# The third k-slice's first load moved from SyncE's queue to ScalarE's, behind the sixth early product

## The chip, the cores and the metric

One core of one Trainium2 chip runs the whole program. The metric is the device time of one execution in microseconds, taken as the median of several runs. A profiled execution gives the trace from which all rows below are read; its times are microseconds from the start of the span.

## The reference

A decoder trunk of two layers over 256 tokens with 1024 features, in float32:

```
for l in range(2):
    x = x + 0.5 * swiglu_ffn(rmsnorm(x), w_ffn1_in, w_ffn1_out)      # 1024 -> 2 x 2816 -> 1024
    u = rmsnorm(x);  q, k, v, g, p, c, gates = split(u @ w_in)
    y_ret, y_pool, y_conv = retention(q, k, v, g), pool(p), conv(c)
    x = x + (gated sum of the three) @ w_out
    x = x + 0.5 * swiglu_ffn(rmsnorm(x), w_ffn2_in, w_ffn2_out)
return rmsnorm(x)
```

The change concerns only the first product of the first layer: x (256 x 1024), scaled by the norm's gain, times the first 512 columns of `w_ffn1_in`. Its contraction runs over 1024 features, which are eight k-slices of 128.

## The kernel before

Every float32 product is made of three fp32r products: each operand is split into a high part (a cast on ScalarE) and a low part (a subtraction on VectorE), and TensorE adds high x high, low x high and high x low in one PSUM accumulator. All weights lie in DRAM in the order of use and come in by SyncE's queue, in halves of 1 MB, into a ring of seven buffers `raw`; ScalarE's `cast` makes `w_hi` and VectorE's `sub` makes `w_lo`.

The opening has a layout of its own. DRAM tensor `first` holds, for each of the eight k-slices, 256 columns of the transposed x and 512 columns of weights, together 3072 bytes a partition; the first slice also holds the gain. `load_step(e, k)` begins the transfer of slice k on the queue of engine e, and the transfer increments `first_landed[k]`. SyncE begins all eight in order, then eight quarters of halves of the second block (L760), then one half of x (L763) and the stream of the ring (L773). No instruction on SyncE waits before these.

ScalarE starts with loading its activation table (L810). Then, in program order, it casts the weights of slice 0 (`cast_first`, L828), and for each slice k from 1 makes `xT_hi` (`first_x_high`, L832) and casts the weights; each waits for `first_landed[k]`. VectorE makes `xT_hi` of slice 0 (L1264), and for every slice `xT_lo` (L1270) and `w_lo` (L1257), behind ScalarE. The counting semaphores keep the slices in order 0 to 7.

TensorE begins with `keep_busy(9)` (L690): nine bf16 products of constants, 128 x 512, into a PSUM buffer that nobody reads, while the first slice is under way. These are the "early products". Then `first_blocks` (L454 to L481) takes the slices in order, for each slice two products of L467, two of L472 and two of L476 (one for each half of the tokens). It waits for `w_hi` (`first_hi`), `xT_lo` and `w_lo` of the slice before the products that use them.

What sets the order is thus the program order on each engine and the counting semaphores; there is no planner. ScalarE has other transfers of its own much later: `par` (L935) and `ident` (L937) at about 47 us, and half of each output at the end (L1226).

Of the kernel before, what the change touches and what calls it, by code (L numbers as in the profile page):

```python
# [15 lines left out]
P = 128  # L16
# [4 lines left out]
KT = D // P  # L21
# [8 lines left out]
NB = 512  # L30
# [16 lines left out]
HALF_AT = 2048  # L47
HALF = P * HALF_AT
STEP = S + NB
FIRST_SIZE = KT + KT * STEP  # L50

W_IN_BLOCK = {M_A: 5, M_B: 6, M_Q: 0, M_K: 1, M_V: 2, M_G: 3, M_P: 4, M_GATE_POOL: 9,
# [57 lines left out]
def trunk(nc, x_in, positions, weights_in, gate_bias, pool_scale, norm_final, params, ident_in,  # L110
          inv_freq_in, decay_in, band_in, first_in, out):
    with ExitStack() as ctx:
# [3 lines left out]
        def sem(name):  # L116
            return ctx.enter_context(nc.semaphore(name))
# [43 lines left out]
        def place(name, shape, dt=F32):  # L161
# [11 lines left out]

        first = nc.alloc_sbuf_tensor_at("first", [P, FIRST_SIZE], F32,
                                        offset=end[0] - 4 * FIRST_SIZE)
        silu_at = end[0]
# [54 lines left out]
        ret = ctx.enter_context(nc.psum_tensor("ret", [P, T, NB], F32))  # L231
# [79 lines left out]
        setup_act = sem("setup_act")  # L311
        end_meansq_ready = sem("end_meansq_ready")
        end_summed = sem("end_summed")
        end_eps_added = sem("end_eps_added")
        end_totalled = sem("end_totalled")
        end_rs_ready = sem("end_rs_ready")
# [27 lines left out]
        def columns(n):  # L344
            return slice(n * NB, (n + 1) * NB)
# [4 lines left out]
        def first_x(k):  # L350
            return first[:, KT + k * STEP:KT + k * STEP + S]

        def first_weights(i):
            if i < KT:
                return first[:, KT + i * STEP + S:KT + (i + 1) * STEP]
            return raw[:, i // 4, columns(i % 4)]
# [12 lines left out]
        def size(hf):  # L369
            return HALF_SIZE[hf // 2 % CHUNKS]  # L370
# [25 lines left out]
        def load_step(e, k):  # L396

            a, b = (KT + k * STEP if k else 0), KT + (k + 1) * STEP
            e.dma_start(first[:, a:b], first_in[P * a:P * b].rearrange("(p n) -> p n", p=P)
                        ).then_inc(first_landed[k], 16)  # L400
# [4 lines left out]
        def _(pe):  # L405
# [280 lines left out]
            def keep_busy(n):  # L686

                one = nc.const_aps.tensor(1.0, (P, 1), BF16)
                for _ in range(n):
                    nc.tensor.matmul(ret[:, 0, :], one.broadcast_to([P, P]),  # L690
                                     one.broadcast_to([P, NB]), start=True, stop=True)

            keep_busy(9)
            for l in range(L):
                ffn(l, 0, (l, 1))
# [4 lines left out]
        def _(sp):  # L700
# [52 lines left out]
            def half_in(hf):  # L753
                return weights_in[hf * HALF:(hf + 1) * HALF].rearrange("(p n) -> p n", p=P)

            for k in range(KT):
                load_step(sp, k)
            for i in range(KT, QUARTERS):
                s = columns(i % 4)
# [7 lines left out]
            for hf in range(FIRST, ALL_HALVES):  # L767
# [4 lines left out]
                n = size(hf)  # L772
# [35 lines left out]
        @block.scalar  # L808
        def _(act):
            nc.scalar.preload_act_table_set("silu_and_others")  # L810

            def cast(hf):
                if hf >= ALL_HALVES:
                    return
                n = size(hf)
                act.wait_ge(raw_landed[hf % RAWS], 16 * loads(hf))
                if hf // 2 % CHUNKS == M_POOL:
                    act.wait_ge(pool_scaled, 2 * (hf // HALVES) + hf % 2 + 1)
                if hf >= HIGHS:
                    wait_half_used(act, hf - HIGHS)  # L820
                nc.scalar.copy(w_hi[:, hf % HIGHS, 0:n], raw[:, hf % RAWS, 0:n]  # L821
                               ).then_inc(hi_split, 1)
# [1165 lines left out]
```

## Time and profile before

| | us |
|---|---|
| median of three runs | 1126.44 |
| lowest and highest | 1126.33, 1127.19 |
| the profiled execution | 1126.32 |
| its span | 1124.5 |
| TensorE busy in the span | 1116.8 |
| VectorE busy | 801.8 |
| ScalarE busy | 649.3 |

The span runs from the first to the last instruction in the trace; the profiled execution's own time is 1.8 us longer. "Busy" counts neither semaphore waits nor the issuing of DMAs. Engines are named PE (TensorE products), PEld (TensorE weight loads), DVE (VectorE), ACT (ScalarE), POOL (GpSimd) and SP (SyncE); a q behind the name is the engine's sequencer, which issues DMAs.

### The profile page before, as it was taken

To read this page: it belongs to the slowest core of one execution; us is meant where nothing else is said; L and a number is where in the kernel's file an instruction comes from. 1 tells how busy PE (TensorE), PEld (TensorE's weight loads), DVE (VectorE), ACT (ScalarE), POOL (GpSimd) and SP (SyncE) were. 2 spreads that over 40 slices of the span, in tenths; PEclk is the share of its full clock that TensorE was granted. 3 is DMA by queue.
4 is the path that set the end of the run, shared out by engine and by line. 5 is a ranking of instruction groups with operands and counts; after the bars stand their busy time and mean duration, and the time that the engine had idled before them with its cause. 6 is when DMAs were issued, how large, how long until landed. Compare 5 with 4: busy or idle time off the path is not lost.

```text
span 1124.5 us, 13052 instructions
## 1 busy us (share of the span) xinstructions
PE 1116.8 (99%) x5005; PEld 924.0 (82%) x5005; DVE 801.8 (71%) x986; ACT 649.3 (58%) x742; POOL 39.0 (3%) x67
## 2 busy tenths in 40 slices
PE   9999999999999999999999999999999999999998
PEld 6888888888888888888888888888888888888886
DVE  6756566899998875655476655378999987665553
ACT  7755546664647765554475554376637477756441
POOL 0000000000200100000000000000002001000000
PEclk9999999999999999999999999999999999999999
DMA  9986665863756686656597666467638667866541
GB/s 362 325 257 207 217 237 180 264 205 128 266 201 195 212 291 210 210 200 224 147 313 235 210 201 227 170 219 246 199 122 275 230 193 230 268 218 224 159 187 38
DMA packets 129710, 244.65 MB, mean 218 GB/s; under 512 B 98912, under 2 KB 99296, under 8 KB 105072
## 3 DMA queue, kind: packets, MB, share of 16 engines
q1 hardware_dynamic: 127296, 237.01, 63.7%
q0 software_dynamic: 1648, 6.06, 1.5%
q8 instruction: 39, 0.64, 0.2%
q10 hardware_dynamic: 704, 0.75, 0.2%
q14 instruction: 23, 0.19, 0.0%
HBM read 219.16 MB, written 1.05 MB: 196 GB/s over the span
## 4 chain that ended last, share of the span: by engine, by line
PE 96%; DVE 1%; DMA 1%; ACT 1%; issue 0%; POOL 0%; SPq 0%; POOLq 0%; DVEq 0%; ACTq 0%
PE acc L423 31%; PE acc L425 31%; PE acc L424 31%; DMA retT_planes<-ret_planes 1%; PE acc L467 1%; PE acc L472 1%; PE acc L476 1%; DMA first<-in_first 1%; DVE w_lo L1250 0%; PE tr L610 0%; PE tr L517 0%; ACT w_hi L821 0%; PE tr L602 0%; PE ret L622 0%; PE ret L624 0%
## 5 line engine op out<-in xcount | busy, mean ns | idle before, releaser
L1250 DVE TENSOR_TENSOR w_lo<-raw,w_hi 128x2048 fp32r<-128x2048 f32 (+2 forms) x204 | 445.4, 2213 | 84.2 <-ACT w_hi L821 83.9
L821 ACT CAST w_hi<-raw 128x2048 fp32r<-128x2048 f32 (+2 forms) x204 | 375.2, 1849 | 216.1 <-PE acc L425 207.2
L423 PE MATMUL acc<-w_hi,xT_hi 128*128 128x512 f32 x1152 | 450.9, 391 | 0.2 <-DVE w_lo L1250 0.2
L425 PE MATMUL acc<-w_hi,xT_lo 128*128 128x512 f32 x1152 | 448.4, 389 | 0.0
L424 PE MATMUL acc<-w_lo,xT_hi 128*128 128x512 f32 x1152 | 448.3, 389 | 0.0
L425 PEld LDWEIGHTS acc<-w_hi,xT_lo 128*128 128x128 f32 x1152 | 216.2, 188 | 45.5
L423 PEld LDWEIGHTS acc<-w_hi,xT_hi 128*128 128x128 f32 x1152 | 216.3, 188 | 45.3 <-DVE w_lo L1250 0.9
L424 PEld LDWEIGHTS acc<-w_lo,xT_hi 128*128 128x128 f32 x1152 | 216.3, 188 | 43.9
L1333 DVE SCALAR_TENSOR_TENSOR h<-acc,rs,silu_gate 128x256 f32<-128x256 f32 x88 | 42.5, 483 | 153.8 <-ACT silu_gate L888 153.5
L424 PE MATMUL acc<-w_lo,hT_hi 128*128 128x512 f32 x348 | 135.4, 389 | 0.0
L423 PE MATMUL acc<-w_hi,hT_hi 128*128 128x512 f32 x348 | 135.4, 389 | 0.0
L425 PE MATMUL acc<-w_hi,hT_lo 128*128 128x512 f32 x348 | 135.4, 389 | 0.0
L888 ACT ACTIVATE silu_gate<-acc,rs 128x256 f32<-128x256 f32 x88 | 41.7, 474 | 106.2 <-PE acc L425 103.9
L1483 DVE SCALAR_TENSOR_TENSOR y<-uT,par,y 128x256 f32<-128x256 f32 x240 | 97.5, 484 | 0.0
L425 PEld LDWEIGHTS acc<-w_hi,hT_lo 128*128 128x128 f32 x348 | 65.3, 188 | 13.7
L424 PEld LDWEIGHTS acc<-w_lo,hT_hi 128*128 128x128 f32 x348 | 65.3, 188 | 13.7
L423 PEld LDWEIGHTS acc<-w_hi,hT_hi 128*128 128x128 f32 x348 | 65.3, 188 | 13.4
L873 ACT COPY h_planes<-h 128x512 uint16<-128x512 uint16 x88 | 50.4, 620 | 8.9 <-DVE h L1333 8.9
L1316 DVE COPY hT_whole<-hT_planes 128x1024 uint16<-128x1024 uint16 x44 | 33.4, 758 | 7.8 <-DMA hT_planes<-h_planes 7.7
L855 ACT ACTIVATE xT_hi<-hT_whole,par 128x128 fp32r<-128x128 f32 x80 | 25.6, 390 | 15.1 <-DVE hT_whole L1295 14.8
L1304 DVE SCALAR_TENSOR_TENSOR xT_lo<-hT_whole,par,xT_hi 128x128 fp32r<-128x128 f32 x80 | 22.8, 346 | 13.6 <-ACT xT_hi L855 13.5
L1322 DVE TENSOR_TENSOR hT_lo<-hT_whole,hT_hi 128x512 fp32r<-128x512 f32 x44 | 30.3, 689 | 0.0
(146 smaller groups left out, 638.2 us busy)
## 6 DMA issues: line engine op xcount, KB each, us to landing
raw<-in_weights SPq DMA_DIRECT2D x192, 1024.0 KB, 5.0
raw<-in_weights SPq DMA_DIRECT2D x8, 512.0 KB, 3.5
raw<-in_weights SPq DMA_DIRECT2D x12, 256.0 KB, 7.9
bias<-in_gate_bias POOLq DMA_DIRECT2D x6, 512.0 KB, 6.6
first<-in_first SPq DMA_DIRECT2D x7, 384.0 KB, 6.6
x<-in_x SPq DMA_DIRECT2D x2, 512.0 KB, 12.2
scale_row<-in_pool_scale POOLq DMA_DIRECT2D x2, 512.0 KB, 7.0
hT_planes<-h_planes SPq DMA_TRANSPOSE x54, 3.0
```

What stands on the lines that cost most here:

```text
L423: nc.tensor.matmul(o, a_hi, b_hi, start=first, stop=False)
L424: nc.tensor.matmul(o, a_hi, b_lo, start=False, stop=False)
L425: return nc.tensor.matmul(o, a_lo, b_hi, start=False, stop=last)
L821: nc.scalar.copy(w_hi[:, hf % HIGHS, 0:n], raw[:, hf % RAWS, 0:n]).then_inc(hi_split, 1)
L855: nc.scalar.activation(xT_hi[:, k, tokens(t)], x_whole[:, i, :], ACT.Copy, scale=gain(l, norm, k)).then_inc(x_hi_ready, 1)
L873: nc.scalar.copy(h_planes[:, :, :, t, :], h[:, t, :].bitcast(U16).rearrange("p (k n a) -> p a k n", k=2, a=2)).then_inc(h_split, 1)
L888: nc.scalar.activation(silu_gate[:, t, :], acc[:, t, IN_BANK[g], 0:256], ACT.Silu, scale=rs[:, t:t + 1]).then_inc(silu_ready, 1)
L1250: nc.vector.tensor_tensor(w_lo[:, hf % RAWS, 0:n], raw[:, hf % RAWS, 0:n], w_hi[:, hf % HIGHS, 0:n].bitcast(F32), ALU.subtract).then_inc(l ...
L1316: nc.vector.tensor_copy(hT_whole[:].rearrange("p k n -> p (k n)").bitcast(U16) .rearrange("p (m a) -> p a m", a=2), hT_planes[:]).then_inc ...
L1322: nc.vector.tensor_tensor(hT_lo[:, 2 * b:2 * b + 2, :], hT_whole[:], hT_hi[:, 2 * b:2 * b + 2, :].bitcast(F32), ALU.subtract).then_inc(hT_ ...
L1333: nc.vector.scalar_tensor_tensor(h[:, t, :], acc[:, t, IN_BANK[g], 256:512], rs[:, t:t + 1], silu_gate[:, t, :], ALU.mult, ALU.mult).then_ ...
L1483: a = nc.vector.scalar_tensor_tensor(y[:, c, :], u, par[:, l, w:w + 1], y[:, c, :], ALU.mult, ALU.add)
```

## The change

The sixth of the nine early products increments a new semaphore `warmed`. ScalarE, behind its table load and ahead of all else, waits for it and then begins the transfer of slice 2 (the third) itself. SyncE begins the slices 0, 1, 3, 4, 5, 6, 7. Size, source, destination and semaphore of the transfer are the same.

```
+SIXTH = 5
...
+        warmed = sem("warmed")
...
             def keep_busy(n):
 
                 one = nc.const_aps.tensor(1.0, (P, 1), BF16)
-                for _ in range(n):
-                    nc.tensor.matmul(ret[:, 0, :], one.broadcast_to([P, P]),
-                                     one.broadcast_to([P, NB]), start=True, stop=True)
+                for i in range(n):
+                    mm = nc.tensor.matmul(ret[:, 0, :], one.broadcast_to([P, P]),
+                                          one.broadcast_to([P, NB]), start=True, stop=True)
+                    if i == SIXTH:
+                        mm.then_inc(warmed, 1)
...
-            for k in range(KT):
+            for k in (0, 1, 3, 4, 5, 6, 7):
                 load_step(sp, k)
...
         def _(act):
             nc.scalar.preload_act_table_set("silu_and_others")
+            act.wait_ge(warmed, 1)
+            load_step(act, 2)
```

## Rows read from the trace of the kernel before

**Rows 1.** The page: the span, and the chain that ended last, by engine and line.

```profile
span 1124.5 us, 13052 instructions
...
PE 96%; DVE 1%; DMA 1%; ACT 1%; issue 0%; POOL 0%; SPq 0%; POOLq 0%; DVEq 0%; ACTq 0%
PE acc L423 31%; PE acc L425 31%; PE acc L424 31%; DMA retT_planes<-ret_planes 1%; PE acc L467 1%; PE acc L472 1%; PE acc L476 1%; DMA first<-in_first 1%; DVE w_lo L1250 0%; PE tr L610 0%; PE tr L517 0%; ACT w_hi L821 0%; PE tr L602 0%; PE ret L622 0%; PE ret L624 0%
```

**Rows 2.** Waits of TensorE, whole span: us in total, times, longest; third also from 9 us.

```profile
PE acc L467 <- ACT w_hi L828: 1.2, 2, 0.7
PE ret L690 <- PEq L1981: 0.8, 1, 0.8
PE acc L423 <- DVE w_lo L1250: 0.2, 1, 0.2
```

**Rows 3.** Chain of waits from 0 to 8.5 us: start, us, what.

```profile
1.66 5.64 DMA first<-in_first
...
7.32 0.51 ACT xT_hi L832
7.83 0.52 ACT w_hi L828
...
8.39 0.50 PE acc L467
```

**Rows 4.** Instructions from 0 to 16 us: start, us, engine, line, count, idle before.

```profile
3.95 0.62 ACT L828 CAST w_hi<-first 128x512 fp32r<-128x512 f32 x1 [1.92 <-DMA first<-in_first]
...
4.71 0.70 PE L467 MATMUL acc<-w_hi,xT_hi 128*128 128x512 f32 x2 [0.51 <-ACT w_hi L828]
...
4.91 0.51 ACT L832 ACTIVATE xT_hi<-first 128x256 fp32r<-128x256 f32 x1 [0.34 <-DMA first<-in_first]
...
7.11 0.61 PE L476 MATMUL acc<-w_lo,xT_hi 128*128 128x512 f32 x2
...
8.32 0.51 ACT L832 ACTIVATE xT_hi<-first 128x256 fp32r<-128x256 f32 x1
```

**Rows 5.** TensorE's early products, in two short windows, same columns.

```profile
2.44 1.06 PE L690 MATMUL ret<-const-bfloat16-1.0 128*128 128x512 bf16 x2
...
3.60 0.60 PE L690 MATMUL ret<-const-bfloat16-1.0 128*128 128x512 bf16 x2
```

**Rows 6.** SyncE's issues: in time, line L399 (ns min/median/max), DMA list (KB, us to landing).

```profile
0.74 0.87 SPq L399 DMA_DIRECT2D first<-in_first  x2
...
L399 SPq DMA_DIRECT2D first<-in_first x8: 393/432/935, 0.7 to 4.0; - x8
...
first<-in_first SPq DMA_DIRECT2D x7, 384.0 KB, 6.6
```

**Rows 7.** ScalarE's own issues: ns min/median/max, and KB, us to landing.

```profile
L937 ACTq DMA_DIRECT2D ident<-in_ident x1: 481/481/481, 47.4 to 47.4; - x1
...
ident<-in_ident ACTq DMA_DIRECT2D x1, 64.0 KB, 7.5
...
out<-gates ACTq DMA_DIRECT2D x1, 256.0 KB, 2.5
```

**Rows 8.** Stretches: busy us of each engine, clock, DMA share, GB/s last.

```profile
0.00:1.75 1.75, 0.97 (x3) 0.43 (x4) 0.15 (x4) 1.00 (x1) 0.20 (x4) 1.00 0.00 0
...
0.00:4.35 4.35, 3.42 (x9) 1.12 (x9) 0.51 (x6) 1.68 (x2) 0.20 (x4) 1.00 0.59 185
...
0.00:4.50 4.50, 3.42 (x9) 1.12 (x9) 0.66 (x6) 1.83 (x2) 0.20 (x4) 1.00 0.60 189
...
0.00:5.10 5.10, 3.81 (x11) 1.50 (x12) 1.26 (x7) 2.09 (x3) 0.20 (x4) 1.00 0.64 201
...
0.00:5.80 5.80, 4.51 (x14) 2.06 (x15) 1.93 (x8) 2.79 (x4) 0.20 (x4) 1.00 0.70 205
...
0.00:7.30 7.30, 6.01 (x20) 3.30 (x21) 2.76 (x9) 2.92 (x4) 0.20 (x4) 1.00 0.73 225
...
7.00:9.00 2.00, 1.33 (x7) 0.77 (x6) 1.11 (x3) 1.68 (x4) 0.00 (x0) 1.00 1.03 403
```

## The prediction

> **What bounds the kernel now.** I read the page first. The chain that ended last is 96% TensorE; the rest of it is small, but one entry of it is the transfer that this change moves, `first<-in_first`, at 1% [rows 1]. The next view is what TensorE waited for, over the whole span and then from 9 us on. The reader is to see that nearly everything stands in the opening: 0.8 us until the first early product and 1.2 us in two waits for ScalarE's `w_hi`; after 9 us there is one wait of 0.2 us in 1115 us [rows 2]. So TensorE runs practically without a gap behind the opening, and what the opening gains or loses should come through to the end one for one, neither grown nor shrunk.
>
> The chain of the opening says which transfer counts. It runs through SyncE's third issue at 1.66 us, the 5.64 us until that slice has landed at 7.30, ScalarE's 0.51 us for `xT_hi` from 7.32, its cast of the weights from 7.83, and TensorE's first product of the third slice at 8.39 [rows 3]. From the landing to the product it is 8.39 - 7.32 = 1.07 us. The list of instructions in order of time shows the other side: TensorE ended the second slice at 7.11 + 0.61 = 7.72, so the gap before the third slice is 8.39 - 7.72 = 0.67 us; and ScalarE takes the fourth slice at 8.32 without any wait, so that one was in by then [rows 4]. The opening's only other gap behind the early products is 0.51 us before 4.71, for the first slice.
>
> **The change, part by part.** *The signal.* The sixth early product also increments a semaphore. The fifth and sixth together start at 2.44 and last 1.06 us, so the sixth ends at 3.50 [rows 5]. No instruction is added to TensorE. I cost this at nothing; what hides it is that the early products' results are used by nobody and three more of them follow.
>
> *ScalarE's wait and issue.* The wait stands behind the table load and ahead of everything else on ScalarE. Queued behind it is the cast of the first slice, for which VectorE and TensorE wait; it starts at 3.95 when that slice lands, and ScalarE is idle for the 1.92 us before [rows 4]. Its issue of `ident` took 0.48 us [rows 7], so it would be busy from 3.50 to 3.98: the cast is delayed by about 0.03 us. The longest issue of the same line on SyncE took 0.935 us [rows 6]; then the cast would start at 4.44, 0.5 us late. That would be hidden as long as the third slice is late anyway, since the first two slices can end 0.67 us later without touching 8.39. Cost: 0 to 0.5 us, taken as 0 because the third slice sets the time. The wait also means that the third slice starts at 3.50 and no longer at 1.66: 1.84 us later by issue.
>
> *SyncE's queue.* One issue of eight goes. The first comes at 0.74 and the third at 1.66 us, so one takes 0.46 us with its gap [rows 3, 6]. Slices 4 to 8, the eight quarters behind them, `x` and the next loads are all issued about 0.46 us earlier. Nobody waits for them now: ScalarE takes the fourth slice without a wait, and TensorE waits for `w_hi` twice, before slices 1 and 3 [rows 2, 4]. Earlier issues into a stream that already moves 403 GB/s [rows 8] gain nothing. Cost 0. They do however place more bytes ahead of or beside the third slice, which is the next item.
>
> *The third slice's landing* is the term that decides. A slice is 384 KB, 0.393 MB (the first has 4 KB more) [rows 6]. No trace row shows a big load on ScalarE's queue, so I bound it. The bytes moved up to a time are the mean rate of a stretch times its length. Slices 1 to 3 are 1.18 MB; 5.80 us x 205 GB/s = 1.189 MB, so their bytes were through at about 5.8 us and the signal came 1.5 us later. Slices 1 and 2 are 0.79 MB; 4.35 x 185 = 0.805, and their landing at 4.91 is 0.6 us later. I keep 0.6 to 1.5 us as the lag between bytes and landing [rows 3, 4, 8]. From the first issue to the first bytes it is 1.0 us (0.74 to 1.75, in which nothing moved) [rows 6, 8]. With 3.50 the new transfer can join at 4.5 us; by then 4.50 x 189 = 0.851 MB were through, that is slices 1 and 2 and a beginning of the next. From there on two queues have work. If they share evenly, the third slice is through when twice its bytes have moved: 0.851 + 0.786 = 1.637 MB, which at the old pace is 7.3 us (7.30 x 225 = 1.643) [rows 8]. With the lag: 7.9 to 8.8 us. If it joins 0.6 us later, at 5.1 us with 1.025 MB, it is 1.811 MB: 0.168 MB more than at 7.30, which 403 GB/s move in 0.4 us, so 7.7 us and a landing of 8.3 to 9.2. If the weak stretch of the old trace does not come back and the engines move 403 GB/s as from 7 to 9 us [rows 8], twice 0.393 MB take 1.95 us: 4.5 + 1.95 + 0.6 = 7.05, or 7.65 from 5.1. So the landing lies between 7.05 and 9.2 by sharing. The wider ends are from ScalarE's own rows: 2.5 us to landing for a 256 KB store beside little else, which with another 0.131 MB at 403 GB/s is 2.8, so 6.3 us; and 7.5 us for `ident`, only a sixth of the size but begun amid the 1024 KB loads, so 11.0 us [rows 7]. I take 7.9, a little below the middle of the sharing cases, since the weak stretch is more likely to be an accident of its time than a fixed pace.
>
> Then TensorE's third slice starts at 7.9 + 1.07 = 8.97, where it was 8.39: +0.58 us. By the two ends of sharing it is 8.12 (-0.27) and 10.27 (+1.88); by the widest ends 7.72 (-0.67, the gap gone; TensorE cannot be earlier than its own second slice) and 12.07 (+3.7). What is late next, if the gap goes: nothing, the fourth slice is needed 1.4 us later and will be landed.
>
> *Sum*: 0 + 0 + 0 + 0.58 = +0.6 us. The profiled execution took 1126.32 us, 1.8 us around a span of 1124.5; the median of the runs is 1126.44, 0.12 above it. I add the sum to the median: **1127.0 us**.
>
> [...]
>
> **The rivals.** *A, the gap goes.* The third slice gets through first, or the weak stretch was a hiccup of one queue that does not return. Landing at or before 7.72 - 1.07 = 6.65. Time -0.67: 1125.8 us. For it: most of the 5.64 us was not bytes. Against it: the issue is 1.84 us later, and at one in 0.46 us SyncE has by then issued slices 4 to 7.
>
> *B, the slower side: the third slice starves and TensorE falls back to its half clock.* [...] TensorE had been busy from its start at about 0.8 us [rows 2] to 3.5 us before the clock rose. Its gaps of 0.51 and 0.67 us did not lower the clock again [rows 4]. If the slice lands like `ident`, at 11.0 us, TensorE stands from 7.72 to 12.07, far longer than any gap that the trace proves harmless; that is +3.7 us, 1130.1 us, and if the clock falls and needs 2.7 us of work to come back as at the start, half of those, +1.35, are lost besides: 1131.5 us, which I take as its time. It decides from a landing of 9.6 us on (+2.3 us, over 0.2%), or from 8.2 if the clock falls as well. The two ends are the same mechanism: only the wait for this slice can feed it. Against it: `ident` met loads with rows of 8 KB, this slice meets rows of 3 KB.
>
> [...]
>
> *C, nothing moves.* The landing is at 7.3 again, within 0.3 us, because sharing and the lost hiccup cancel: 1126.4 us.
>
> **How the numbers follow.** My forecast (landing 7.6 to 9.2) has 0.53, C 0.24, A 0.16, B 0.07. The runs of before lie 1126.33 to 1127.19, and 0.2%, 2.25 us, is about what a measurement of this kernel can tell from no change. The forecast, C and A all stay within it, as all three gaps of the opening together (0.78 + 0.51 + 0.67) are 1.96 us; so faster by over 0.2% has 0.01, for what I do not see. B gives slower 0.07, and within 0.2% has 0.92. The range holds A at its lower end with the spread of the runs, 1125.6, and above the forecast the late end of sharing (+1.88) with a little of that spread, 1128.6; what is left out is B and half of the edges.
>
> **What would show it.** In the new trace: ScalarE's issue of `first` near 3.5 us and 0.45 us long, and its first cast still at 3.95 to 4.0; the landing of the third slice (the start of its `xT_hi` on ScalarE) between 7.6 and 9.2 us; TensorE's third slice 1.07 us after it; TensorE's waits behind 9 or 10 us still under 1 us in sum; products at 0.61 us a pair without a break. A landing before 7.0 proves A and my sharing wrong; pairs of products at double length in the opening prove B; a difference of the two times that is not the difference of the third slice's start proves the one-for-one rule wrong.

## The result and the profile after

| | before | changed |
|---|---|---|
| median, us | 1126.46 (6 runs) | 1132.06 (6 runs) |
| lowest and highest | 1125.99, 1127.19 | 1131.74, 1132.70 |
| profiled execution, and its span | 1126.32, 1124.5 | 1131.74, 1129.9 |

The ratio is 1.0054 with a 95% interval of 1.0043 to 1.0064: the change costs 5.6 us, 0.5%. I had forecast 1127.0 with a range up to 1128.6; the time came out 0.6 us above rival B's 1131.5, to which I had given 0.07.

The waits of TensorE over the whole span of the changed kernel (us in total, times, longest) are to be compared with [rows 2]. `L425` and `L469` are the lines 423 and 467 of before:

```profile
PE acc L469 <- ACT w_hi L834: 3.7, 1, 3.7
PE ret L692 <- PEq L1987: 0.8, 1, 0.8
PE acc L425 <- DVE w_lo L1256: 0.2, 1, 0.2
```

There is again nothing behind the opening but 0.2 us. The chain from 0 to 14 us (start, us, what) is to be compared with [rows 3]:

```profile
3.53 7.55 DMA first<-in_first
...
11.11 0.51 ACT xT_hi L838
...
12.18 0.73 PE acc L469 x2
```

ScalarE's issue takes place at 3.53 us, as forecast, but the slice lands only 7.55 us later, at 11.09, where it was 7.30. TensorE's third slice starts at 12.18 and not at 8.39: 3.79 us. The start is again 1.07 us behind the start of ScalarE's `xT_hi`.

The rest of the loss is the clock. The first fence has instructions from the list in order of time, the second rows of stretches (busy time per engine, granted clock third from the end, DMA share, GB/s), all of the changed kernel:

```profile
7.87 0.61 PE L478 MATMUL acc<-w_lo,xT_hi 128*128 128x512 f32 x2
...
13.37 1.05 PE L478 MATMUL acc<-w_lo,xT_hi 128*128 128x512 f32 x2
...
17.54 0.62 PE L478 MATMUL acc<-w_lo,xT_hi 128*128 128x512 f32 x2
```

```profile
12.00:14.00 2.00, 1.82 (x6) 1.49 (x7) 1.98 (x5) 2.00 (x6) 0.00 (x0) 0.76 1.05 402
14.00:16.00 2.00, 2.00 (x6) 1.52 (x6) 2.00 (x5) 2.00 (x5) 0.00 (x0) 0.50 1.04 393
16.00:18.00 2.00, 2.00 (x10) 1.62 (x9) 2.00 (x5) 2.00 (x5) 0.00 (x0) 0.89 1.08 422
```

TensorE stood 3.69 us, from the end of the second slice at 8.49 to 12.18. (The second slice ended at 8.49 and not at 7.72, because slice 0 came 0.18 us later and the products ran slowly for longer in this execution: the first slice's first pair took 1.19 us, where it was 0.70 in [rows 4], though the clock column reads 1.00 there. The wait for the third slice hides this.) Within a microsecond of its going on, its granted clock fell from 1.00 (12 to 13 us) to 0.50 (from about 13.1 to 16.4 us), and a pair of products took 1.05 us where it takes 0.61 at 1.00. The loss is the missing part of the clock times the stretch: 2 x (0.24 + 0.50 + 0.11) = 1.70 us. Together 3.79 + 1.70 = 5.49 us, and the spans differ by 5.4, so these two parts account for the whole loss.

What the transfer waited for is seen in the DMA queues. These are rows of three stretches of the changed kernel, 3.5 to 7.6, 7.6 to 8 and 8 to 11 us (queue: packets, MB, share of the engines); q1 is SyncE's queue, q10 ScalarE's:

```profile
q1 hardware_dynamic: 482, 1.32, 94.5%
...
q1 hardware_dynamic: 53, 0.14, 84.5%
q10 hardware_dynamic: 8, 0.02, 16.5%
...
q1 hardware_dynamic: 314, 0.84, 71.4%
q10 hardware_dynamic: 136, 0.37, 31.3%
```

For 4.1 us after its issue not one byte moved on ScalarE's queue, while SyncE's moved 1.32 MB. Only then did the two queues move side by side, and not evenly: 0.84 MB against 0.37 from 8 to 11 us. SyncE's queue had moved 1.79 MB up to 7.6 us, which is less than the 2.36 MB of the six slices ahead; so the wait did not last until all of them were through. The list of issues shows beside what the slice landed: SyncE's issue at 3.08 us (slice 6, the sixth in the order of issue), ScalarE's at 3.53, and SyncE's at 3.55 (KB, us to landing, each from a window inside the issue; the two last overlap):

```profile
first<-in_first SPq DMA_DIRECT2D x1, 384.0 KB, 8.0
...
first<-in_first ACTq DMA_DIRECT2D x1, 384.0 KB, 7.6
first<-in_first SPq DMA_DIRECT2D x1, 384.0 KB, 8.5
```

Slice 6 landed at 11.1, slice 2 at 11.1, slice 7 at 12.05. In the kernel before, the seventh issue, also at 3.55, landed 7.6 us later, at 11.15. The slice landed when the seventh transfer of before had landed, and seventh is what it was by time of issue. It did not pass slice 6, but it cost it something: the sixth issue of before landed at 3.08 + 7.1 = 10.2, and here at 11.1, together with slice 2.

### The profile page after: what moved, and what is told of

Read it like the earlier page. It is cut to its first block, busy times and chain, and to the rows that moved or that the text cites. A ratio compares the mean times of both kernels' runs of the same rounds, so it can differ in the third digit from the quotient of the medians.

```text
span 1129.9 us, 13052 instructions
## 1 busy us (share of the span) xinstructions
PE 1119.5 (99%) x5005; PEld 925.9 (82%) x5005; DVE 801.8 (71%) x986; ACT 648.6 (57%) x742; POOL 40.2 (4%) x67
## 3 DMA queue, kind: packets, MB, share of 16 engines
HBM read 219.16 MB, written 1.05 MB: 195 GB/s over the span
## 4 chain that ended last, share of the span: by engine, by line
PE 96%; DMA 1%; DVE 1%; ACT 1%; issue 0%; POOL 0%; POOLq 0%; DVEq 0%; ACTq 0%
PE acc L425 31%; PE acc L427 31%; PE acc L426 31%; DMA retT_planes<-ret_planes 1%; DMA first<-in_first 1%; PE acc L469 1%; PE acc L478 1%; PE acc L474 1%; DVE w_lo L1256 0%; PE tr L612 0%; PE ret L692 0%; PE tr L519 0%; ACT w_hi L827 0%; PE tr L604 0%; PE ret L626 0%
## 5 line engine op out<-in xcount | busy, mean ns | idle before, releaser
L425 PE MATMUL acc<-w_hi,xT_hi 128*128 128x512 f32 x1152 | 450.9, 391 | 0.2 <-DVE w_lo L1256 0.2
L425 PEld LDWEIGHTS acc<-w_hi,xT_hi 128*128 128x128 f32 x1152 | 216.3, 188 | 45.4 <-DVE w_lo L1256 0.8
L425 PE MATMUL acc<-w_hi,hT_hi 128*128 128x512 f32 x348 | 135.4, 389 | 0.0
L425 PEld LDWEIGHTS acc<-w_hi,hT_hi 128*128 128x128 f32 x348 | 65.3, 188 | 13.4
L1284 DVE SCALAR_TENSOR_TENSOR x<-acc,x 128x512 f32<-128x512 f32 x23 | 15.8, 688 | 20.7 <-PE acc L427 20.7
```

Source lines behind the costliest of these rows:

```text
L425: nc.tensor.matmul(o, a_hi, b_hi, start=first, stop=False)
```

## The experiments

Two theories stood at the outset. *Backlog*: whatever has been issued ahead on either engine goes first; six slices stood ahead. *Queue*: ScalarE's own queue needs some 4 us from an issue to its first bytes.

### e1: the seventh place on SyncE's own queue

```
-            for k in range(KT):
+            for k in (0, 1, 3, 4, 5, 6, 2, 7):
                 load_step(sp, k)
```

> SyncE alone issues the eight slices, in the order 0, 1, 3, 4, 5, 6, 2, 7; ScalarE issues nothing, so slice 2 has the place in the order of issue that it had in the changed kernel (seventh), but on the same queue as the others. Theory backlog (what delays the slice is the six slices issued ahead of it, whichever queue it is on): landing at about 11.2 us as in the changed kernel (11.09), TensorE's third slice from about 12.3, median 1131.5 to 1132.5 us. Theory queue (ScalarE's own queue needs 4.2 us from an issue to its first bytes, whatever is ahead): the slice would then owe its lateness to the queue, and without it the seventh place should be served as the seventh slice was before (10.2 us or so), TensorE from 11.3, 1130.5 us at most. The two differ by about 1 us, so this run alone bounds the queue's part rather than deciding.

Median 1132.56 us, ratio 1.0054 (1.0039 to 1.0069), the same as the change within the intervals, and at the upper edge of the range of "backlog" (0.06 us above it). The chain of its trace:

```profile
3.55 7.50 DMA first<-in_first
...
11.08 0.51 ACT xT_hi L832
...
12.15 1.22 PE acc L467 x2
```

The landing at 3.55 + 7.50 = 11.05 us is the change's. ScalarE's queue, its wait and its issue together are worth nothing that shows; the seventh place alone gives the same landing. The clock was low for longer here: the granted clock was 0.50 from 11 to 17 us, and the third slice's first pair shows it (1.22 us in the chain, against 0.73 in the change).

### e2: ScalarE's queue without the backlog

```
             for k in (0, 1, 3, 4, 5, 6, 7):
+                if k == 3:
+                    sp.wait_ge(warmed, 1)
                 load_step(sp, k)
```

> The changed kernel, but SyncE also waits for the sixth early product after it has issued slices 0 and 1; so ScalarE issues slice 2 at 3.53 us on its own queue as in the changed kernel, with only two slices ahead of it. Theory backlog: first bytes about 1 us after the issue, at 4.5 to 4.8 us; landing at 6.1 to 7.2; no or little gap on TensorE before the third slice (0 to 0.5 us), no fall of the clock, 1126.0 to 1127.0 us. Theory queue: first bytes of slice 2 at 7.7 us again, landing 9.3 to 9.8, TensorE's third slice at 10.4 to 10.9, 1128.5 to 1131 us. This run tells the two apart.

Median 1126.88 us, ratio 1.0006 (0.9996 to 1.0015): by the medians 0.8 us of the loss remain, and they do not stand clear of nothing. Its chain, and its queues from 3.5 to 5.3 and 5.2 to 5.6 us:

```profile
3.54 4.08 DMA first<-in_first
...
7.64 0.51 ACT xT_hi L840
```

```profile
q1 hardware_dynamic: 173, 0.47, 77.2%
...
q10 hardware_dynamic: 16, 0.05, 43.4%
q1 hardware_dynamic: 17, 0.05, 32.1%
```

The same issue at the same moment moves bytes from about 5.3 us on and lands 4.08 us after it. The theory "queue" (some 4 us whatever is ahead) falls. The landing is 0.4 us later than its range in the expectation, and the first bytes 0.5 us later than expected.

### e3: ScalarE issues at the start

```
+            load_step(act, 2)
             nc.scalar.preload_act_table_set("silu_and_others")
-            act.wait_ge(warmed, 1)
-            load_step(act, 2)
```

> ScalarE issues slice 2 with no wait, ahead of its table load, at about 0.75 us; everything else as in the changed kernel. Theory backlog: it is first or second in the order of issue, first bytes at about 1.8 us, landing at 4.5 to 5.8 us beside slices 0 and 1, which share with it and land up to 1 us later than in the changed kernel (4.1 and 5.1 us). TensorE starts at 4.7 to 5.6 us and has no gap before the third slice; 1125.6 to 1127.0 us. Theory queue: first bytes at about 5 us, landing 6.5 to 7.5, 1126 to 1127 us. The time hardly tells them apart, the first bytes on ScalarE's queue do.

Median 1127.83 us, ratio 1.0011 (1.0001 to 1.0021). Instructions of its trace, in which ScalarE's issue is at 0.75 us:

```profile
5.03 0.62 ACT L831 CAST w_hi<-first 128x512 fp32r<-128x512 f32 x1 [2.56 <-DMA first<-in_first]
...
5.79 1.19 PE L469 MATMUL acc<-w_hi,xT_hi 128*128 128x512 f32 x2 [1.02 <-ACT w_hi L831]
...
7.64 1.06 PE L478 MATMUL acc<-w_lo,xT_hi 128*128 128x512 f32 x2
```

The third slice no longer waits for its transfer, but the first one now does: it shares with the third and lands 1.1 us later (5.03 against 3.95 in [rows 4]). TensorE started 1.1 us later, and slowly still: pairs at 1.06 us up to the second slice, where the kernel before had pairs of 0.60 us since its early products [rows 5]. They are as long as the pairs at a granted clock of 0.50 in the change (1.05 us), but the clock column of e3 reads 1.00 from 0 to 20 us, so a low clock is my reading of their length. The time is 0.8 us above my range, and these slow pairs, which I had not counted, are the likely reason. That the wait of 1.0 us kept them slow is not shown: in the change TensorE did not wait before the first slice, and its first pair took 1.19 us all the same. The ten executions lie in two groups, four at 1126.5 to 1126.7 us and six at 1127.8 to 1128.3; the traced one is of the upper. The slice landed at 0.75 + 4.4 = 5.1 us and ScalarE's first bytes moved at about 2.4, 1.6 us after the issue, with one slice issued at the same moment; this speaks against "queue" as well.

### e4: TensorE kept busy in the gap

```
                         if g == k == 0:
                             pe.wait_ge(first_x_hi, 1)
+                        if g == 0 and k == 2:
+                            keep_busy(16)
...
-                    if i == SIXTH:
+                    if n == 9 and i == SIXTH:
```

> The changed kernel with sixteen more products of constants on TensorE between the second and the third slice, into the bank that the early products use and nobody reads; the slice's transfer is untouched. They take 16 x 0.21 = 3.4 us of the 3.7 us that TensorE stands. Theory of the clock (1.7 us of the 5.5 us are the half clock after the gap, 3.8 us are the late slice): the landing stays at 11.1 us, the third slice starts at 12.2 us, its pairs of products take 0.62 us and not 1.05, and the time falls by 1.7 us to 1130.0 to 1130.8 us. Rival (the lost clock is only how the trace models the ends, or the rest is lost later): 1131.7 to 1132.7 us as in the changed kernel.

Median 1129.87 us, ratio 1.0033 (1.0021 to 1.0045), against 1.0054 for the change. Two steps of its chain, and a pair behind the gap from the list of instructions:

```profile
3.54 7.67 DMA first<-in_first
...
12.30 0.74 PE acc L471 x2
...
13.35 0.62 PE L480 MATMUL acc<-w_lo,xT_hi 128*128 128x512 f32 x2
```

The slice is as late as in the change (landing 11.21, third slice at 12.30), but the pairs stay at 0.62 us and the granted clock at 1.00 from 7 to 20 us. The change was 1132.06 - 1126.46 = 5.60 us above the runs of before beside it, this run is 1129.87 - 1126.09 = 3.78 us above its own: 1.8 us come back, where the trace of the change had 1.7. What remains is the late slice alone (12.30 - 8.39 = 3.91). So in the change it was the idle gap that let the clock fall, and its share is some 1.8 us.

### e5 and e7: fewer slices ahead, by an earlier signal

```
-SIXTH = 5
+SIXTH = 2        # e5;  e7: SIXTH = 0
```

> The changed kernel with the signal behind the third early product, so ScalarE issues slice 2 at about 2.25 us, with four slices ahead of it in the order of issue (0, 1, 3, 4). Theory backlog: first bytes at about 4.5 to 5.5 us, landing at 8.0 to 9.3 us (the fifth slice landed at 9.25 before; sharing may make it earlier), TensorE's third slice at 9.1 to 10.4, no fall of the clock, 1126.8 to 1128.2 us. Rival (only issues late in the opening, past some point, are delayed): landing by 7.3 us, 1126.0 to 1126.5 us.

Median 1128.63 us, ratio 1.0026 (1.0017 to 1.0035); issue at 2.25, landing at 9.14 us, third slice at 10.23:

```profile
2.25 6.89 DMA first<-in_first
...
10.23 0.73 PE acc L469 x2
...
11.62 0.85 PE acc L478 x2
```

The landing is in the range of "backlog"; the time is 0.4 us above it. After a gap of 2.5 us the clock fell in this execution, to a granted 0.54 from 11 to 12 us and 0.50 from 12 to 14, which I had excluded (the pair at 11.62 takes 0.85 us in the chain, where e10's take 0.46). The ten executions lie in two groups, six at 1128.3 to 1128.7 and four at 1129.7 to 1130.6; the profiled one, 1129.66, is of the upper. The mean granted clock of the upper four is 0.998, that of the others 0.999 to 1.000, so the clock may not have fallen in the lower ones. That is a weak sign: e9's traced execution has 0.998 as well, with 1.00 from 0 to 20 us. Of e5's only this execution has a trace. The median is of the lower group, so the fall does not explain the 0.4 us; what does is open.

> The changed kernel with the signal behind the first early product: ScalarE issues slice 2 at about 1.45 us, behind slices 0 and 1 and ahead of SyncE's third issue at 1.66, so with the place in the order that SyncE gave it before. Theory backlog: first bytes at 3.0 to 4.0 us, landing 5.8 to 7.3 us, gap of TensorE 0 to 0.67 us, 1125.5 to 1126.7 us against 1126.1 to 1126.5 for the kernel before: no difference that can be told. Rival (being on ScalarE's queue costs about 0.6 us beside SyncE's issues in any place): landing 7.6 to 8.0, 1126.7 to 1127.2 us.

Median 1126.48 us, ratio 1.0002 (0.9993 to 1.0011): with SyncE's old place in the order, the third, the change does nothing. The profiled execution landed later than both theories had it, at 8.33 us:

```profile
1.40 6.93 DMA first<-in_first
```

It took 1127.06 us, the second slowest of eleven, which reach down to 1125.62. ScalarE's queue moved its first bytes at 4.1 us, 0.34 MB up to 5.3 us, and the last 0.06 MB only from there to 8 us, in which time SyncE's queue moved 1.01 MB. So most of the slice was in early and a small rest of it came late, beside transfers that were issued behind it. Why the rest was late in that one is open.

### e8 and e10: the place in the order against the time of the issue

e8 lets four slices go ahead and issues at 3.53 us; e10 moves only SyncE's waiting further back.

```
             for k in (0, 1, 3, 4, 5, 6, 7):
+                if k == 5:
+                    sp.wait_ge(warmed, 1)     # e10: 2, and the eighth product also increments it
                 load_step(sp, k)
```

> The changed kernel, but SyncE waits for the sixth early product after it has issued slices 0, 1, 3 and 4: ScalarE issues slice 2 at 3.53 us with four slices ahead, as many as in e5_third_product, where it was issued at 2.25 (first bytes 5.0 us, landing 9.14 us). Theory backlog, counted in place: the time of the issue does not matter while the transfers ahead are not through, so first bytes at 4.8 to 5.8 us and landing at 7.5 to 9.2 us; 1126.8 to 1128.8 us. Rival (a fixed wait of 2.5 to 4 us from an issue on ScalarE's queue to its first bytes whenever SyncE is busy): first bytes at 6.0 to 7.5, landing 9 to 11 us, 1128.5 to 1132 us.

Median 1130.60 us, ratio 1.0039 (1.0024 to 1.0053); landing at 10.41 us, first bytes at 7.0 us. My theory as I had put it failed here, and the rival's numbers held. The two issues at the same moment, SyncE's of slice 5 and ScalarE's of slice 2, to landing:

```profile
first<-in_first SPq DMA_DIRECT2D x1, 384.0 KB, 6.7
first<-in_first ACTq DMA_DIRECT2D x1, 384.0 KB, 6.9
```

Both were released by the same product, and SyncE's landed first. That suggested that slice 2 was sixth and not fifth; e10 tests it.

> e8_four_ahead with SyncE's wait moved from the sixth to the eighth early product (about 4.2 to 4.6 us), so ScalarE's issue of slice 2 at 3.53 us no longer meets SyncE's fifth issue of `first` at the same moment; the same four slices are ahead. In e8 the slice landed at 10.41. Theory place in the order (in e8 SyncE's issue at the same moment went first, so five were ahead): now fifth, landing at 8.2 to 9.4 us as the fifth did in the kernel before (9.25), TensorE's third slice at 9.3 to 10.5, 1126.9 to 1129.3 us. Rival (an issue on ScalarE's queue is slow by itself while SyncE's slices move, whatever stands beside it): landing at 9.8 to 10.6 us again, 1129.8 to 1131 us.

Median 1127.87 us, ratio 1.0020 (1.0010 to 1.0029):

```profile
3.53 5.13 DMA first<-in_first
...
8.69 0.51 ACT xT_hi L840
...
9.76 0.73 PE acc L469 x2
```

The issue, its time, its queue and the four slices ahead are the same. SyncE's fifth issue no longer stands at the same moment; it and all behind it come some 0.85 us later (SyncE's next stream begins at 5.94 us and not at 5.09). This brings the landing from 10.41 to 8.66 us and the median down by 2.7 us, 1.75 of it the landing; the rest goes with the clock, which in e8 stood at 0.50 from 12 to 14 us and in e10 at 1.00. The rival "slow by itself" falls. Whether the one competitor or the later ones made the difference is not told apart.

### e6 and e9: bytes or rows

Both are e2 with pieces of x issued by SyncE ahead of its wait: in e6 four of 64 KB in rows of 512 bytes, in e9 one of 256 KB in rows of 2048.

```
                 if k == 3:
+                    for j in range(4):                        # e6
+                        load_x(0, slice(j * P, (j + 1) * P))
+                    load_x(0, slice(0, NB))                   # e9, in place of the loop
                     sp.wait_ge(warmed, 1)
```

> Slice 2 issued by ScalarE at 3.53 us with six transfers ahead of it as in the changed kernel, but four of them are small: between slice 1 and the wait SyncE issues four pieces of x of 64 KB (128 rows of 512 bytes each) in place of slices 3, 4, 5 and 6, and the remaining slices behind the sixth product, as in e2_no_backlog. Theory bytes (what is ahead counts by the data that must be moved): 0.26 MB more than in e2 (first bytes 5.1, landing 7.6 us), so first bytes by 5.1 to 5.8 us, landing 7.6 to 8.3 us, 1126.7 to 1127.8 us. Theory count (what is ahead counts by transfers or rows, the making of the descriptors being the bottleneck): first bytes at 7 to 7.6 us, landing 9.0 to 10.0 us, 1128.2 to 1131 us.

Median 1130.64 us, ratio 1.0040 (1.0026 to 1.0054). Packets and queues from 3.5 to 4.9 and from 4.9 to 5.3 us, the chain, the stretch 4.5 to 8 us (GB/s last), and a pair behind the gap:

```profile
DMA packets 581, 0.49 MB, mean 351 GB/s; under 512 B 61, under 2 KB 493, under 8 KB 581
q1 hardware_dynamic: 581, 0.49, 103.5%
...
DMA packets 107, 0.07 MB, mean 164 GB/s; under 512 B 19, under 2 KB 99, under 8 KB 107
q10 hardware_dynamic: 8, 0.02, 44.9%
q1 hardware_dynamic: 99, 0.04, 36.4%
```

```profile
3.53 6.88 DMA first<-in_first
```

```profile
4.50:8.00 3.50, 3.50 (x12) 2.73 (x12) 2.00 (x4) 1.10 (x3) 0.00 (x0) 1.00 0.84 240
```

```profile
12.55 0.62 PE L478 MATMUL acc<-w_lo,xT_hi 128*128 128x512 f32 x2
```

Six transfers ahead did not delay the first bytes: they came at 5.0 us, sooner than in e2 (5.3). So a count of transfers is not what holds the queue up. The landing at 10.41 us was foretold by neither theory. TensorE stood 2.98 us here, longer than in e5, and the clock did not fall in this execution: it was granted at 1.00 from 11 to 20 us, and pairs stay at 0.62 us. It is the fastest of the four.

> e6_small_backlog with one piece of 256 KB (128 rows of 2048 bytes) in place of the four of 64 KB (512 rows of 512 bytes): as many bytes ahead of slice 2, a quarter of the rows. In e6 the first bytes came at 4.75 us, as by bytes, but the landing only at 10.41, later than either theory had it. Theory small rows (512 rows of 512 bytes take the engines as long as far more bytes would): first bytes 4.7 to 5.3, landing 7.6 to 8.4 us, 1126.7 to 1127.8 us. Theory x (reading a piece of x is what slows the queue, by its rows 4 KB apart or its place in DRAM, or it was an accident of that run): landing 9.5 to 10.5 us again, 1129.5 to 1131 us.

Median 1127.55 us, ratio 1.0019 (1.0010 to 1.0029):

```profile
3.53 4.29 DMA first<-in_first
```

```profile
4.50:8.00 3.50, 3.29 (x13) 2.34 (x12) 2.34 (x5) 1.51 (x4) 0.00 (x0) 1.00 1.04 381
```

The same bytes in a quarter of the rows: landing at 7.82 us, as by "small rows" (first bytes at 5.5 us, 0.2 later than that theory), and 381 GB/s in the stretch in which e6 moved 240. That looks like the small rows, but e6's packets speak against it. Of its 512 rows of 512 bytes, 493 - 61 = 432 moved from 3.5 to 4.9 us, at 351 GB/s, and the other 99 - 19 = 80 up to 5.3 us. The slow pace came after them: 237 GB/s from 5.3 to 8 us, when none of them moved. A weak stretch stands there in other traces too: from 5.3 to 7 us the kernel before moved 255 GB/s and e1 253, but e2 372 and e9 375. So the small rows are not shown to be the cause, and it stays open. The ten executions of e9 go from 1126.6 to 1130.7 us, and the four of e6 from 1129.4 to 1132.4, on another chip.

The landings of slice 2 in all runs in which only slices of 384 KB stand ahead, beside the kernel before. "Place" counts the issues of both engines by time, with SyncE's first where both come at the same moment; the landing of the same place before is the issue's start plus its time to landing in that trace:

```
kernel   issue  engine   place  landing   same place before
changed  3.53   ScalarE  7      11.09     3.55 + 7.6 = 11.15
e4       3.54   ScalarE  7      11.21     11.15
e1       3.55   SyncE    7      11.05     11.15
e8       3.53   ScalarE  6      10.41     3.08 + 7.1 = 10.2
e5       2.25   ScalarE  5       9.14     2.60 + 6.6 =  9.2
e10      3.53   ScalarE  5       8.66      9.2
e2       3.54   ScalarE  4       7.61     2.13 + 6.2 =  8.3
e7       1.40   ScalarE  3       8.33     1.66 + 5.6 =  7.3
e3       0.75   ScalarE  2       5.1      1.20 + 3.7 =  4.9
```

The rows of before from which this is taken, one for each issue from the second to the seventh:

```profile
first<-in_first SPq DMA_DIRECT2D x1, 384.0 KB, 3.7
...
first<-in_first SPq DMA_DIRECT2D x1, 384.0 KB, 5.6
...
first<-in_first SPq DMA_DIRECT2D x1, 384.0 KB, 6.2
...
first<-in_first SPq DMA_DIRECT2D x1, 384.0 KB, 6.6
...
first<-in_first SPq DMA_DIRECT2D x1, 384.0 KB, 7.1
...
first<-in_first SPq DMA_DIRECT2D x1, 384.0 KB, 7.6
```

Eight of nine fall within 0.7 us of the old place's landing, whichever queue and time the issue had; e7, 1.0 us later, is the exception. Five of them (the change, e4, e8, e10, e2) have the same issue at the same time on the same queue, and their landings go from 11.2 down to 7.6 us with what SyncE has issued by then. No run pointed to a version faster than the kernel before: with ScalarE's issue the best was e7, which is the same as before.

## Why the prediction was wrong

*What bounds, and one for one.* Right. The gap before the third slice grew from 0.67 to 3.69 us and came through to the end; TensorE's waits behind it stayed at 0.2 us.

*The signal and ScalarE's issue.* Right: issue at 3.53 us, 0.39 us long, and the first cast at 3.9 to 4.2 in all runs with it (4.13 in the change, where slice 0 itself landed later).

*SyncE's queue.* Costed at 0, right as to its own waits. But I treated the earlier issues as a small matter "ahead of or beside the third slice", and there the error begins.

*The third slice's landing: the failed step.* I wrote: "With 3.50 the new transfer can join at 4.5 us", from the 1.0 us that the very first issue needed in an idle machine, and "if they share evenly, the third slice is through when twice its bytes have moved". Once it began, the transfer took about as long as I had put it: 3.4 us from the first bytes to the landing in the working, 3.5 measured (7.6 to 11.1), though the sharing was not even (136 packets on q10, 314 on q1 from 8 to 11 us). The joining was wrong: 7.6 us and not 4.5, and these 3.1 us are nearly all of the 3.2 by which the landing was missed. In e2, where little stood ahead, the landing at 7.61 us was near my 7.9, but with first bytes at 5.3, so this is no proof of my sum. The term should have been the seventh place's landing. The rows for it were in the trace of before: the issue at 3.55 us on SyncE took 7.6 us to land, from which 11.15 follows, and with 1.07 us a third slice at 12.2. I had not taken the issues apart one by one; I used the sum of bytes instead and let a second queue jump the line. The fall of the clock (1.70 us) is the second term; the sum had it at nothing, since with a landing at 7.9 no long gap arises. `ident`'s 7.5 us [rows 7] were the warning; I set them aside because it "met loads with rows of 8 KB". The changed kernel shows how weak that was: 7.55 us.

*Rival B* was right as a mechanism and in its numbers: landing 11.0 (11.09), third slice at 12.07 (12.18), 3.7 us (3.79) and 1.35 us for the clock (1.70 by the trace, 1.8 by e4), 1131.5 us (1132.06). It had the landing from `ident`'s 7.5 us, which has a sixth of the size and stood behind other loads; no run shows that the two times have one cause, so their close agreement may be luck. The 1.35 us are half of the 2.7 us in which the early products were slow. That the clock was low there is read from the lengths of the pairs [rows 5]; the clock column of [rows 8] reads 1.00 all the while. The changed kernel shows length and clock together, 1.05 us a pair at a granted 0.50 and 0.61 at 1.00, and its 0.50 lasted some 3.3 us. Its chance of 0.07 was the misjudgement.

*Range and chances.* I kept the widest end, 12.07, out of the range by a chance that no row supported.

## What to carry to other kernels

In this kernel a transfer's place in the order of issue over both engines gave its landing within 0.7 us in eight of the nine runs with only slices of one size ahead, and the second queue did not pass the backlog. So before moving an issue, count what will then stand ahead of it, and read the landing of that place from the trace, one issue at a time. An issue that must be early has to be early, or the others must be held back (landing at 7.61 us in e2 and 8.66 in e10, against 11.09 in the change, all issued at 3.53 or 3.54). And a wait of TensorE is to be priced twice, once for its length and once for the granted clock of 0.50 that may follow: it followed the gaps of 3.69 us here and of 2.5 us in e5, but not that of 2.98 in e6.

## What was not expected of the hardware

From its issue to its first bytes ScalarE's queue took 4.1 us with six slices of 384 KB issued ahead, 3.5 us in e8 and 2.7 us in e10 with four, 1.8 us with two (e2), and 1.6 us with one issued at the same moment (e3). In e8 and e2 SyncE issued one more at that moment. Not all that stood ahead had gone: SyncE's queue had moved 1.79 MB of 2.36 by then in the change, 1.36 of 1.57 in e10, 1.11 of 1.57 in e5. What makes the queue wait was not resolved; the count of transfers is ruled out by e6, and bytes still to be moved would fit in the main. Of two issues at the same moment ScalarE's landed second, by 0.2 us in e8.

From 5.3 to 7 us the DMA engines moved 255 GB/s in the kernel before, 253 in e1 and 197 in e6, but 372 in e2, 375 in e9 and 390 in e7; no run says why.

TensorE's granted clock fell to 0.50 with gaps of 3.69 (the change), 4.33 (e1), 3.62 (e8) and 2.51 us (e5), and stayed at 1.00 with gaps of 2.98 (e6), 1.84 (e10) or 0.95 (e2). So the length of the gap alone does not decide. In e1 the clock stood at 0.50 already from 11 to 12 us, before TensorE went on at 12.15; in the other three it fell 0.3 to 1 us after TensorE had gone on. In the opening, too, the products became fast at different times: pairs went from 1.06 to 0.60 us within the early products in the kernel before [rows 5], from 1.19 or 1.20 to 0.62 in the first slice in the change and e6, to 0.71 in the first slice in e7, and from 1.06 to 0.63 in the second slice in e3. The clock column reads 1.00 up to 10 us in all of them; that the clock was low at first is read from the lengths, 1.06 us as against 1.05 at a granted 0.50 in the change.
